# Prompt attention with scores and maxima by pairs of heads, and VectorE's maxima, weights and copies in another order

**Profiler page.** The page is one execution under the profiler, slowest core; times in us unless marked ns, Lnnn a source line. Parts: engine busy times, 40 slices in busy tenths (PEclk is TensorE's granted clock), DMA queues, the critical chain, the costliest instruction groups (busy, mean ns, idle before and its releaser), DMA issues. The chain is left out here.

```text
span 3482.8 us, 68793 instructions
## 1 busy us (share of the span) xinstructions
PE 3225.3 (93%) x28367; PEld 2962.1 (85%) x28367; DVE 1965.0 (56%) x2523; ACT 1223.5 (35%) x1830; POOL 524.0 (15%) x636
## 2 busy tenths in 40 slices
PE   6999999899779998788789959999999999999997
PEld 6999999888757877544449959999999999999997
DVE  4444442233266664256542277777777777777776
ACT  5333332122236654144312153333333333333333
POOL 3222120044523332553000000000000000000000
PEclk8999999999979998789889979999999999999999
DMA  6343343466464440754342312332333333323332
GB/s 197 97 134 115 111 119 102 126 177 151 90 231 193 192 186 26 205 138 102 93 153 85 97 40 94 97 110 91 102 105 97 104 97 97 109 91 99 108 97 92
DMA packets 485588, 413.92 MB, mean 119 GB/s; under 512 B 122226, under 2 KB 436816, under 8 KB 480696
## 3 DMA queue, kind: packets, MB, share of 16 engines
q1 hardware_dynamic: 465672, 294.06, 29.1%
q0 software_dynamic: 19152, 116.10, 9.3%
q10 hardware_dynamic: 512, 0.00, 0.0%
HBM read 373.39 MB, written 64.01 MB: 126 GB/s over the span
## 5 line engine op out<-in xcount | busy, mean ns | idle before, releaser
L2737 PE MATMUL d_ps<-f_t_hi,f_w_hi 128*128 128x260 f32 x2464 | 699.3, 284 | 40.8 <-DVE f_t_lo_r L3007 33.2
L2738 PE MATMUL d_ps<-f_t_lo_r,f_w_hi 128*128 128x260 f32 x2464 | 698.2, 283 | 0.0
L2737 PEld LDWEIGHTS d_ps<-f_t_hi,f_w_hi 128*128 128x128 f32 x2464 | 466.4, 189 | 41.6 <-issue 33.7
L2738 PEld LDWEIGHTS d_ps<-f_t_lo_r,f_w_hi 128*128 128x128 f32 x2464 | 466.7, 189 | 0.0
L2756 PE MATMUL d_ps<-f_hid_r,f_w_hi 128*128 128x260 f32 x2816 | 457.2, 283 | 0.0
L2799 ACT CAST f_w_hi<-f_raw 128x1024 fp32r<-128x1024 f32 x242 | 253.9, 1049 | 499.5 <-PE d_ps L2756 268.9
L2739 PE MATMUL d_ps<-f_t_hi,f_raw_r 128*128 128x260 f32 x1408 | 398.8, 283 | 0.0
L2756 PEld LDWEIGHTS d_ps<-f_hid_r,f_w_hi 128*128 128x128 f32 x2816 | 388.6, 189 | 0.0
L2879 DVE TENSOR_TENSOR f_raw_r<-f_raw,f_w_hi 128x1024 fp32r<-128x1024 f32 x242 | 296.0, 1223 | 50.0 <-ACT f_w_hi L2799 50.0
L53 PE MATMUL p_ps<-xh,p_w_hi 128*128 128x260 f32 (+1 forms) x1504 | 312.5, 289 | 10.8 <-DVE p_w_lo L522 10.8
L55 PE MATMUL p_ps<-xl,p_w_hi 128*128 128x260 f32 (+1 forms) x1504 | 307.7, 286 | 0.0
(11 more groups left out here) (483 smaller groups left out, 5739.4 us busy)
## 6 DMA issues: line engine op xcount, KB each, us to landing
p_w<-in_w_in SPq DMA_DIRECT2D x46, 1024.0 KB, 5.5
f_raw<-in_w_gate SPq DMA_DIRECT2D x88, 512.0 KB, 3.8
f_raw<-in_w_up SPq DMA_DIRECT2D x88, 512.0 KB, 3.8
f_raw<-in_w_down SPq DMA_DIRECT2D x66, 512.0 KB, 3.5
wo_raw<-in_w_o SPq DMA_DIRECT2D x16, 1024.0 KB, 5.3
f_sums<-in_w_down SPq DMA_DIRECT2D x22, 512.0 KB, 3.4
rk_chunks<-p_outb POOLq DMA_DIRECT2D x8, 1280.0 KB, 5.8
s_cur<-rk_chunks SPq DMA_DIRECT2D x8, 1280.0 KB, 6.9
```

What stands on the lines that cost most here:

```text
L2737: pe.matmul(out, w, xh, start=(m < 4 and k == 0), stop=False, skip_group_check=True)
L2738: pe.matmul(out, w, xl, start=False, stop=False, skip_group_check=True)
```

**Timings so far.**

- measured, median of 3: 3489.51 us
- profiled execution, its own time: 3484.44 us
- its span: 3482.8 us
- granted TensorE clock, mean: 0.955
- PE / DVE / ACT busy, whole span: 93% / 56% / 35%
- stretch of the units, 1491 to 1719 us: PE / DVE / ACT busy: 196.08 / 144.10 / 98.41 us of 228

**Reference program.**

```python
def window_prompt(q, win_kv):            # slc_attend: the same over the picked blocks
    ...
        s = jnp.einsum('bqhgd,bkhd->bqhgk', q_blk, kv_blk[:, :, 0]).astype(jnp.float32) * SCALE
        mask = ((n * Q_BLOCK + ki)[None, :] >= 0) & (diff >= 0) & (diff < WINDOW)
        p = masked_softmax(s, mask[None, :, None, None, :])
        return jnp.einsum('bqhgk,bkhd->bqhgd', p.astype(kv_blk.dtype), kv_blk[:, :, 1])

def nsa_combine(gates, o_cmp, o_slc, o_win):
    o = gates[:, :, 0] * o_cmp + gates[:, :, 1] * o_slc + gates[:, :, 2] * o_win
```

**Change tried.** Scores, masks, maxima and negations are made for two heads at a time, with a signal for each pair. TensorE makes the first pair of the scores of unit u+2 before it turns the blocks of unit u, and the second pair after the first turned block. VectorE's order for each u was: maxima of u+1, copies of u, weights of u+1; it is now: first maxima of u+2, weights of u+1, second maxima of u+2, copies of u. ScalarE makes all four exponentials of u+1 and then its copies of u, where a copy stood between the two pairs.

```diff
-                def scores(u):
+                def scores(u, pair):
...
-                    for q in range(4):
+                    for q in (2 * pair, 2 * pair + 1):
                         if u:
                             pe.wait_ge(e_done, 4 * (u - 1) + q + 1)
                         pe.matmul(ps[:, q, 0:w], qT[half(q), 2 * i + q // 2, t * P:(t + 1) * P], kT[half(q), i, br, 0:w],
                                   start=True, stop=False, skip_group_check=True)
-                    for q in range(4):
+                    for q in (2 * pair, 2 * pair + 1):
                         last = pe.matmul(ps[:, q, t * P:w], g.ident_r[:], causal_r[:], start=False, stop=True,
                                          skip_group_check=True)
                     last.then_inc(s_done, 1)
...
-                scores(0)
-                scores(1)
+                for u in range(2):
+                    for pair in range(2):
+                        scores(u, pair)
                 for u in range(NU):
+                    if u + 2 < NU:
+                        scores(u + 2, 0)
                     for j in range(units[u][1] + 1):
                         n = first_block[u] + j
                         turn(n)
                         if n >= 3 and n % 2:
                             values(n - 3)
-                    if u + 2 < NU:
-                        scores(u + 2)
+                        if j == 0 and u + 2 < NU:
+                            scores(u + 2, 1)
...
                 def exps(u, q):
-                    if q == 0:
-                        act.wait_ge(nm_done, u + 1)
+                    if q % 2 == 0:
+                        act.wait_ge(nm_done, 2 * u + q // 2 + 1)
                         if u >= 2:
                             act.wait_ge(t_done, first_block[u - 1])
...
-                    for pair in range(2):
-                        if u + 1 < NU:
-                            exps(u + 1, 2 * pair)
-                            exps(u + 1, 2 * pair + 1)
-                        for n in own[pair:pair + 1]:
-                            keep_block(act, act.copy, n, pta)
+                    if u + 1 < NU:
+                        for q in range(4):
+                            exps(u + 1, q)
+                    for n in own:
+                        keep_block(act, act.copy, n, pta)
...
-                def maxima(u):
-                    us = slice(4 * u, 4 * u + 4)
-                    dve.wait_ge(s_done, u + 1)
-                    dve.reduce_max(mx[:, us], ps[:, 0:4, 0:width(u)], AX_X).then_inc(max_done, 1)
-                    dve.wait_ge(max_done, u + 1)
+                def maxima(u, pair):
+                    us = slice(4 * u + 2 * pair, 4 * u + 2 * pair + 2)
+                    dve.wait_ge(s_done, 2 * u + pair + 1)
+                    dve.reduce_max(mx[:, us], ps[:, 2 * pair:2 * pair + 2, 0:width(u)], AX_X).then_inc(max_done, 1)
+                    dve.wait_ge(max_done, 2 * u + pair + 1)
                     dve.tensor_scalar(nm[:, us], mx[:, us], -SCALE, None, ALU.mult).then_inc(nm_done, 1)
...
-                maxima(0)
+                maxima(0, 0)
+                maxima(0, 1)
+                maxima(1, 0)
                 weights(0)
+                maxima(1, 1)
                 for u in range(NU):
+                    if u + 2 < NU:
+                        maxima(u + 2, 0)
                     if u + 1 < NU:
-                        maxima(u + 1)
+                        weights(u + 1)
+                    if u + 2 < NU:
+                        maxima(u + 2, 1)
                     for j in range(units[u][1] + 1):
                         n = first_block[u] + j
                         if n % 2 == 0:
                             keep_block(dve, dve.tensor_copy, n, ptd)
-                    if u + 1 < NU:
-                        weights(u + 1)
                     if u >= 2 and u % 2 == 1:
                         keep_out((u - 3) // 2)
```

More of the change, by code:

```diff
@@ L2263, in _ @@
                     block_turn(t)
-                def scores(u):
+                def scores(u, pair):
                     i, t, br = units[u]
                     w = width(u)
-                    if u == 0:
+                    if u == 0 and pair == 0:
                         pe.wait_ge(cs_ready, NQ)
```

**Outcome.** About level: a run takes 0.39% more time than it did.

The changed kernel took 3503.0 us (median of 18 runs, 3494.31 to 3519.5) against 3489.59 us (18 runs, 3482.25 to 3501.34): ratio 1.0039, 95% interval 1.003 to 1.0049. It is 13.4 us slower, where 10 us faster was forecast. The profiled execution took 3503.66 us, its span 3502.0 us.

The account below looks back on a forecast made before the run. No engine was taken as full; a loop between VectorE and ScalarE bounds the stage. Unit gains less late-copy losses gave 2.5 us a head, 10 us over four: 3480 us from 3489.5, range 3467 to 3493 us.

Parts of the forecast that it names:

- starting the exponentials early: Attention-unit loop: the next unit's first two exponentials start before VectorE's weights are done; narrow units after the first win 0.8 to 2.1 us.
- late copies: VectorE's copies (692 ns) come after both maxima and weights: first 128-key unit 5.3 to 7.8 us, second 384-key unit loses 1.7.
- the gains and losses that the prediction listed: Per key head: narrow units win 1.7, 1.6, 0.8, 2.1 us; losses 2.5 and 1.7; 512-key units gain 0.5 and nothing.
- the 512-key units gain 0.5 and nothing: The two 512-key units of each key head: intervals between first exponentials get 0.5 us shorter and stay unchanged.
- one head times four: Whole stage: a gain of 2.5 us per key head, taken over four heads as 10 us.
- The rival: VectorE reaches the first maximum late; losses of 2.5 and 1.7 us stay, 17 us over four heads: 3507 us; no separate chance.
- What the pairs cost: VectorE: a second maximum and negation add about 0.34 us per unit, 11 us in all, half in idle time.

**Why the prediction was wrong.**

The forecast was 3480 us from 3489.5, a small gain from starting the exponentials early, mostly eaten by late copies. It came from going through the new order by the durations of the old trace, for one key head and times four. Measured were 3503.0 us, 13.4 us slower.

**The main cause.** The new order puts VectorE's copies of turned blocks behind the weights and the second maxima. In each key head TensorE then stands idle for 2.0 to 2.1 us before the third turn of the first 384-key unit and for 0.93 us after it, and falls to 1.2 GHz. The interval that follows, from the first exponential of the first 512-key unit to the next unit's, took 12.2 to 14.1 us, 13.37 us on the mean of the eight heads of two profiles; before the change it took 8.8. With three plain matmuls per head put into that gap, whose results nobody uses ("fillers" below), and nothing else changed, it took 9.04 us at full clock in every head. That is 4.3 us per head, 17 us over four, and the kernel went from 3503.0 us, 1.0039 of the time before, to 3486.0 us, 0.9986 of the time before that was measured beside it (95% interval 0.9964 to 1.0008). Six such matmuls per head kept the clock up as well, 9.09 or 9.10 us in every head. The Trainium skill, "TensorE: Matmul & The Clock Gate", section "HAM oscillation — how this bites in real kernels", describes a kernel in which TensorE waits for DMA between bursts of matmuls, and each next burst starts cold. The trace here agrees in part: the wait is for VectorE, and in seven heads of eight the four turns right behind it still took 0.66 us, as at full clock; there the granted clock fell only behind the second wait, in the third head to 0.63 on the mean of the interval.

**Seven of the eight units were forecast well.** Intervals from one unit's first exponential to the next, in us. "Before" is the second key head of the kernel before; "forecast" applies to it the gains and losses that the prediction listed; the last two columns are the third head of the changed kernel, without and with three fillers per head:

| unit | before | forecast | after | with three fillers |
|---|---|---|---|---|
| 128 keys, first | 5.2 | 7.8 | 7.87 | 7.87 |
| 128, second | 4.4 | 2.7 | 2.89 | 2.89 |
| 256, first | 6.2 | 4.6 | 4.32 | 4.32 |
| 256, second | 6.1 | 5.3 | 5.06 | 5.07 |
| 384, first | 7.8 | 5.7 | 6.10 | 6.09 |
| 384, second | 7.3 | 9.0 | 9.00 | 8.99 |
| 512, first | 8.9 | 8.4 | **13.71** | 9.04 |
| 512, second | 8.4 | 8.4 | 8.02 | 8.02 |

Seven of eight lie within 0.4 us of the forecast, the late copies under the first 128-key unit and in the second 384-key unit among them. **The step that failed** is "the 512-key units gain 0.5 and nothing": the first of them lost about 4.5 us (13.37 against 8.8). TensorE's durations were held at those of the old trace, although the forecast itself had TensorE's third turn wait for a late copy, and so an idle engine ahead of this unit. The kernel before had half-clock stretches in its own trace, with a granted clock of 0.73 on the mean of the last interval of its third head, so the speed was open to doubt.

**A second term was left out: the end.** The sum was one head times four. But from the last unit's first exponential to the end of the stage the kernel before takes 17.69 us, the changed one 23.45, and with three fillers still 23.42. Before and after (start and end, length, busy times of TensorE's matmuls and weight loads, VectorE, ScalarE and GpSimd, granted clock, share of DMA, GB/s):

```profile
1707.91:1725.60 17.69, 9.82 (x54) 5.14 (x54) 6.22 (x13) 6.07 (x14) 0.06 (x1) 0.80 0.14 30
```

```profile
1720.55:1744.00 23.45, 13.31 (x70) 6.90 (x70) 7.04 (x14) 6.17 (x14) 0.05 (x1) 0.80 0.11 23
```

In the old order the copies of the unit before the last run beside the last exponentials (the first at 1707.78 us, with exponentials from 1707.91); in the new one they stand behind the last weights (1725.68 us, with exponentials from 1720.55). These 5.7 us take back more than half of the 10 us forecast: with three fillers the stage, from its mask to the next stage's first load, took 270.3 us against 275.5, the mean of two profiles before, 5.2 us less.

**The rival came near the time by luck.** 3507 us was priced as the early exponentials gaining nothing. They did gain: the 128- and 256-key units behind the first and the first 384-key unit came in 1.0 to 1.9 us shorter each (before and after, table). The forecast's range, 3467 to 3493 us, left no room for a clock that changes with the order.

**What the pairs cost was right, what they gain was missed.** VectorE's maxima and negations were to grow by 11 us; by the groups they grew from 53.2 to 64.6 us. But the prediction counted the pairs as a cost and looked for the gain in the new order. With the pairs alone and the old order kept, the kernel took 3471.27 us, ratio 0.9945 (0.9926 to 0.9964), 17 us less than the kernel before. So the new order lost this gain and more, and not by the clock alone: with three fillers the stage took 270.3 us, with the pairs alone 258.6. Of these 11.7 us, 6.1 lie behind the last unit's first exponential (23.42 against 17.33 us) and about 5.5 in the units ahead of it; which wait makes the 5.5 us stays open, and there is one profile of each.

**What stays open.** The stage is 9.3 us longer by two profiles each, the kernel 13.4 us by the medians. Behind the stage the profiles differ by at most 1.4 us; the rest, some 3 to 4 us, lies ahead of it or in the spread of the stage. In the stretch ahead all profiles scatter over 15 us with the same code. Why the clock falls in some heads and not in others after the same idle times isn't shown either.

**What to carry to other kernels.**

When a reordering is priced by going through it with the old durations, write down TensorE's idle times in the new order too, and price the stretch behind the longest at half clock as a rival: here 2.1 and 0.93 us of idle time cost 4.3 us per head, more than any unit had gained. To tell a clock loss from an order loss, fill the gap with matmuls into a bank that is overwritten next: if the slow stretch recovers and the stretch ahead keeps its length, it was the clock. And a software pipeline that runs further ahead pays at its end: count the drain once, beside the gain per unit. A change of two parts is better tried one part at a time: here the pairs alone gained 17 us, and the order put on top of them lost it.

**What the runs showed of the hardware.**

The fall of the clock isn't decided by the idle times alone. With VectorE's copies put ahead of the second maxima, TensorE had idle times of 0.68 to 0.74 and 0.93 us on the way into the first 512-key unit in all four heads. It kept a granted clock of 1.00 in two of them (9.03 and 9.04 us) and fell to 0.72 and 0.63 in the others (12.21 and 13.73 us); the largest idle time, 0.74 us, stands in a head that kept its clock. The Trainium skill, "TensorE: Matmul & The Clock Gate", section "A second HAM failure mode: psum-queue depth-cycling", tells of a kernel whose clock goes up and down through frequent short idles. Two heads at 1.00 and two below it, after nearly the same idle times, fit that. So the time of this order changes from head to head, and one profile of it may show the better or the worse case.

A filler needs its own measurement: a 512-column fp32 matmul took 0.92 us (four in 3.70 us), and six per head held up the next turn by 1.3 us, 5.2 us over four heads: the kernel took 1.0021 of the time before with six and 0.9986 with three. The stage took 276.6 us with six and 270.3 with three; the rest of the difference between the two times lies outside the stage, in code that is the same.
